# One turned unit for the gate columns, nine-unit modulation periods, and a sigmoid four steps later

### What is the reference?

```python
# first block: the input projection; gts are its last 48 columns (3 gates for each of 16 heads)
z = rms_norm(h) @ w_in                       # 256 x 2048 times 2048 x 4656
u, g_lru, q, kc, vc, ksel, vsel, kw, vw, gts = split(z)
gt = sigmoid(gts).reshape(B, S, G, R, 3)
o = gt[..., 0:1] * o_c + gt[..., 1:2] * o_s + gt[..., 2:3] * o_w
...
f = square(relu(rms_norm(h) @ mlp_w1)) @ mlp_w2
# second block: modulation of layer 0 (shift and scale), and the conv branch of the context
shift, scale, gate = split(silu(c) @ w_mod[l] + b_mod[l])
u = a_conv * sigmoid(b_conv)
```

### What was edited?

The gate columns become one unit that holds all 16 k tiles (768 numbers for each partition), with the weights stationary (48 columns) and 256 tokens moving; its result stands transposed in `zgT`, lies in the place of `modp_a`, and is turned back, copied to `zgt` and flipped in the next stage. The 32 modulation units stand at the 36 full units in periods of nine, two of them together behind every eighth unit of a period and the column steps at steps 4 and 8 of it. ScalarE's sigmoid in the MLP stage goes from side step 0 to side step 4.

```diff
...
             sst = sb("sst", [P, 4, 4, 4], F32, st)
+        zgT = modp_a[0:GATES, 0:SEQ]
         kT = h[:, :, :].rearrange("p b (j t) -> p (b j) t", t=SEQ)
...
+        MOD0_LAST = [9 * (m_ // 2) + (3, 7)[m_ % 2] for m_ in range(MODSS)]
+        MOD0_AT = {}
+        for m_ in range(MODSS):
+            first = 9 * (m_ // 2) + 5 * (m_ % 2)
+            for j in range(4):
+                MOD0_AT.setdefault(min(first + j, MOD0_LAST[m_]), []).append(4 * m_ + j)
+
         def laid(order):
...
         order = []
-        for n in range(40):
-            order += ["in1" if n < 36 else "in1g"] + (["mod0"] if n % 5 < 4 else [])
+        for n in range(37):
+            order += ["in1" if n < 36 else "in1g"] + ["mod0"] * len(MOD0_AT.get(n, ()))
         order += ["in2_0c"] * 5 + ["cmp", "in2_0c", "in2_0c"] * 4 + ["in2_0c"] * 35
...
             return xs[UPC * i:UPC * i + UPC]
+
+        def used(t, x):
+
+            if x.ph.width == CH:
+                return t[:, :, :]
+            return t[:, :, :].rearrange("p a b -> p (a b)")[:, 0:KT * x.ph.width]
...
                                  src[:, 8 * (x.u % 2):8 * (x.u % 2) + 8, :]).then_inc(raw_in[x.slot], 16)
+                elif x.ph.name == "in1g":
+                    sp.dma_start(used(raw[:, x.slot], x).rearrange("p (k n) -> p k n", n=GATES), x.ph.w[:, :, wcols(x.ph, 0)])\
+                      .then_inc(raw_in[x.slot], 16)
                 elif x.ph.kind == "pp":
...
+            def gates_unit(x, A):
+
+                pe.wait_ge(lo_ready, x.s + 1)
+                pe.wait_ge(half_out, x.a - 1)
+                hi_, lo_ = A
+                w = GATES
+                dst = ps[0:w, half(x, 0)[1], 0:SEQ]
+                wh, wl = used(whi[:, x.s % 2], x), used(wlo[:, x.s % 2], x)
+                for k in range(KT):
+                    c_ = slice(k * w, k * w + w)
+                    mm(dst, wh[:, c_], hi_[:, k, :], start=(k == 0), stop=False)
+                    ins = mm(dst, wh[:, c_], lo_[:, k, :], start=False, stop=False)
+                    if k == KT - 1:
+                        ins.then_inc(half_done, 1)
+                    ins = mm(dst, wl[:, c_], hi_[:, k, :], start=False, stop=(k == KT - 1))
                 ins.then_inc(unit_used, 1)
...
                     pe.wait_ge(a_lo, PR["mix1"]["t0"] + 2 * (n + 1))
-                hand_unit(x, AX_)
-                if n % 5 == 4:
-                    pe.wait_ge(ev("modp_in"), n // 5 + 1)
+                hand_unit(x, AX_) if x.ph.name == "in1" else gates_unit(x, AX_)
+                if n - 1 in MOD0_LAST:
+                    pe.wait_ge(ev("modp_in"), MOD0_LAST.index(n - 1) + 1)
                     mod_columns(modp_a, 3)
-                else:
-                    y = MOD0[4 * (n // 5) + n % 5]
+                for y in [MOD0[i] for i in MOD0_AT.get(n, ())]:
                     if y.p == 0:
...
                 pe.wait_ge(a_lo, PR["m2_01"]["t0"] + 8)
+                for b in range(TB):
+                    ins = nc.tensor.transpose(ps[:, 7, b * GATES:b * GATES + GATES], zgT[:, b * P:b * P + P], eye[0:GATES, 0:GATES])
+                ins.then_inc(ev("nsa_gr"), 1)
                 for j in range(8):
...
                 ins.then_inc(ev("nsa_qT"), 1)
-                for b in range(TB):
-                    ins = mm(ps[:, 7, b * GATES:b * GATES + GATES], flip[:, :], zgt[:, b, :], start=True, stop=True)
-                ins.then_inc(ev("nsa_gr"), 1)
                 for half_ in range(2):
...
                     if half_ == 0:
+                        pe.wait_ge(ev("zgt_in"), 1)
+                        for b in range(TB):
+                            ins = mm(ps[:, 7, b * GATES:b * GATES + GATES], flip[:, :], zgt[:, b, :], start=True, stop=True)
+                        ins.then_inc(ev("nsa_gr"), 1)
                         pe.wait_ge(ev("nsa_qc"), 1)
...
                     act.wait_ge(unit_used, x.s - 1)
-                w = x.ph.width
-                A(whi[:, x.s % 2, :, 0:w], raw[:, x.slot, :, 0:w], ACT.Copy).then_inc(hi_ready, 1)
+                A(used(whi[:, x.s % 2], x), used(raw[:, x.slot], x), ACT.Copy).then_inc(hi_ready, 1)
...
             def totals():
...
                 for m_ in range(MODSS):
-                    yield 5 * m_ + 3
+                    yield MOD0_LAST[m_]
                     mod_part(m_, MOD0[4 * m_ + 3], modp_a[:, :], 3)
...
                         A(kdup[b][:, 4 * i:4 * i + 4, 0, :], k4(b, src), ACT.Copy).then_inc(ev("nsa_dup"), 1)
-                yield 1
-                act.wait_ge(ev("nsa_gr"), 1)
+                yield 3
+                act.wait_ge(ev("nsa_gr"), 2)
                 A(gsig[:, :, :], ps[:, 7, 0:TB * GATES].rearrange("p (b n) -> p b n", b=TB), ACT.Sigmoid).then_inc(ev("nsa_gs"), 1)
...
             def context():
...
-                yield 0
+                yield 4
                 act.wait_ge(ev("e_in"), E_IN["u"])
                 A(cb[:, :, :], cb[:, :, :], ACT.Sigmoid).then_inc(ev("e_sqrt"), 1)
-                for n in range(128):
+                for n in range(5, 128):
                     yield n
...
                 dve.wait_ge(hi_ready, x.s + 1)
-                w = x.ph.width
-                V.tensor_tensor(wlo[:, x.s % 2, :, 0:w], raw[:, x.slot, :, 0:w], f32v(whi[:, x.s % 2, :, 0:w]),
+                V.tensor_tensor(used(wlo[:, x.s % 2], x), used(raw[:, x.slot], x), f32v(used(whi[:, x.s % 2], x)),
                                 ALU.subtract).then_inc(lo_ready, 1)
...
-                w = CH if j < 9 else GATES
                 for b in range(TB):
...
                     dve.wait_ge(unit_used, 4 * j + 4) if b else dve.wait_ge(half_done, j + 1)
-                    V.tensor_copy(kept(j)[:, b], ps[:, a % 3, 0:w]).then_inc(half_out, 1)
+                    V.tensor_copy(kept(j)[:, b], ps[:, a % 3, :]).then_inc(half_out, 1)
+
+            def keep_gates(x):
+
+                dve.wait_ge(unit_used, x.s + 1)
+                for b in range(TB):
+                    V.tensor_copy(zgT[:, b * P:b * P + P], ps[0:GATES, half(x, 0)[1], b * P:b * P + P]).then_inc(half_out, 1)
...
             def mod_columns():
...
                 for m_ in range(MODSS):
-                    yield 5 * m_ + 4
+                    yield MOD0_LAST[m_] + 1
                     mod_set(0, m_, m_ + 1)
...
                     beside(n)
+            keep_gates(IN1[-1])
             for hf, hs in enumerate(halves):
...
                 yield 0
+                dve.wait_ge(ev("nsa_gr"), 1)
+                V.tensor_copy(zgt[:, :, :], ps[:, 7, 0:TB * GATES].rearrange("p (b n) -> p b n", b=TB)).then_inc(ev("zgt_in"), 1)
                 for b in range(TB):
...
```

More of the change, by code:

```diff
@@ L522, in kept @@
                 return zq[:, :, (i - 4) * CH:(i - 4) * CH + CH]
-            if i < 9:
-                return zkv[:, :, :, :].rearrange("p b s n -> p b (s n)")[:, :, (i - 6) * CH:(i - 6) * CH + CH]
-            return zgt[:, :, :]
+            return zkv[:, :, :, :].rearrange("p b s n -> p b (s n)")[:, :, (i - 6) * CH:(i - 6) * CH + CH]
         class Beside:
@@ L550, in build @@
                   "nsa_dup", "nsa_dup2", "nsa_w2", "nsa_G", "nsa_qT", "nsa_qc", "nsa_kT",
-                  "nsa_kc", "nsa_gr", "nsa_gs", "blk_ready", "cmp_g", "cmp_o", "cmp_c", "S_psum", "S_sc", "S_max",
+                  "nsa_kc", "nsa_gr", "zgt_in", "nsa_gs", "blk_ready", "cmp_g", "cmp_o", "cmp_c", "S_psum", "S_sc", "S_max",
                   "S_exp", "S_T", "S_PT", "S_pv", "S_o", "gb_in", "post_rms", "post_done", "ctx_in", "fin_ready", "out_done",
@@ L590, in _ @@
                 else:
-                    sp.dma_start(raw[:, x.slot, :, 0:x.ph.width], x.ph.w[:, UK * x.k:UK * x.k + UK, wcols(x.ph, x.col)])\
+                    sp.dma_start(raw[:, x.slot], x.ph.w[:, UK * x.k:UK * x.k + UK, wcols(x.ph, x.col)])\
                       .then_inc(raw_in[x.slot], 16)
@@ L635, in hand_unit @@
                     tt = slice(b * P, b * P + P)
-                    dst = ps[:, bank, 0:w]
+                    dst = ps[:, bank, :]
                     for k in range(UK):
                         kk, nth = UK * x.k + k, UK * x.u + k
-                        mm(dst, hi_[:, kk, tt], whi[:, x.s % 2, k, 0:w], start=(nth == 0), stop=False)
-                        mm(dst, hi_[:, kk, tt], wlo[:, x.s % 2, k, 0:w], start=False, stop=False)
-                        ins = mm(dst, lo_[:, kk, tt], whi[:, x.s % 2, k, 0:w], start=False, stop=(nth == KT - 1))
+                        mm(dst, hi_[:, kk, tt], whi[:, x.s % 2, k, :], start=(nth == 0), stop=False)
+                        mm(dst, hi_[:, kk, tt], wlo[:, x.s % 2, k, :], start=False, stop=False)
+                        ins = mm(dst, lo_[:, kk, tt], whi[:, x.s % 2, k, :], start=False, stop=(nth == KT - 1))
                     if x.u == UPC - 1 and b == 0:
                         ins.then_inc(half_done, 1)
+                ins.then_inc(unit_used, 1)
+            def gates_unit(x, A):
[12 more added lines that the diff above has]
```

(1 more changed line is left out.)

### Where does the old version spend its time?

One profiled execution on the slowest core, in us unless ns is written; L12 is line 12 of the kernel. 1 busy time (PEld: TensorE's weight loads), 2 busy tenths in 40 slices (PEclk: granted clock), 3 DMA queues, 4 the chain that ended last, 5 costly groups with the idle time before them and its releaser, 6 DMA issues.

```text
span 2905.1 us, 32293 instructions
## 1 busy us (share of the span) xinstructions
PE 2795.1 (96%) x13403; PEld 2188.4 (75%) x13403; DVE 1680.8 (58%) x1906; ACT 1237.5 (43%) x1493; POOL 316.7 (11%) x260
## 2 busy tenths in 40 slices
PE   4999899999979999999999999999999999999998
PEld 3777788888857777777777787887778788777776
DVE  3545455655545556555444564558885654678754
ACT  3444224544443333333343443444555444444543
POOL 1000100000013000000000020024200011312001
PEclk9999799999989999999999999999999999999999
DMA  6877466446577776676777666565444655553453
GB/s 217 282 252 265 153 210 207 152 145 244 189 245 255 277 243 233 234 248 219 270 250 240 231 212 218 202 231 166 153 134 170 206 185 196 169 168 131 163 172 129
DMA packets 292353, 600.29 MB, mean 207 GB/s; under 512 B 12482, under 2 KB 19210, under 8 KB 290032
## 3 DMA queue, kind: packets, MB, share of 16 engines
q1 hardware_dynamic: 278272, 545.69, 55.6%
q0 software_dynamic: 10960, 49.10, 4.7%
q10 hardware_dynamic: 2976, 3.45, 0.4%
HBM read 585.02 MB, written 13.17 MB: 206 GB/s over the span
## 4 chain that ended last, share of the span: by engine, by line
PE 61%; DVE 7%; ACT 2%; DMA 1%; issue 1%; POOL 0%; ACTq 0%; POOLq 0%; DVEq 0%
PE ps L639 17%; PE ps L641 17%; PE ps L640 17%; DVE wlo L1793 3%; PE ps L650 2%; DVE bvx L2314 2%; ACT whi L1229 1%; PE ps L1043 1%; PE ps L1061 1%; DVE ex L2294 0%; PE ps L1130 0%; PE ps L1154 0%; PE ps L621 0%; PE ps L863 0%; DMA h_d<-h 0%
## 5 line engine op out<-in xcount | busy, mean ns | idle before, releaser
L1793 DVE TENSOR_TENSOR wlo<-raw,whi 128x2048 fp32r<-128x2048 f32 x420 | 973.9, 2319 | 996.2 <-ACT whi L1229 995.4
L1229 ACT ACTIVATE whi<-raw 128x2048 fp32r<-128x2048 f32 x420 | 797.4, 1899 | 1376.6 <-PE ps L641 1165.6
L639 PE MATMUL ps<-whi,ay_hi 128*128 128x512 f32 x1728 | 689.9, 399 | 12.3 <-DVE wlo L1793 8.1
L639 PE MATMUL ps<-whi,ax_hi 128*128 128x512 f32 (+1 forms) x1632 | 652.6, 400 | 25.0 <-DVE wlo L1793 22.7
L641 PE MATMUL ps<-whi,ay_lo 128*128 128x512 f32 x1728 | 675.0, 391 | 0.0
L640 PE MATMUL ps<-wlo,ay_hi 128*128 128x512 f32 x1728 | 674.4, 390 | 0.0
L641 PE MATMUL ps<-whi,ax_lo 128*128 128x512 f32 (+1 forms) x1632 | 637.0, 390 | 0.0
L640 PE MATMUL ps<-wlo,ax_hi 128*128 128x512 f32 (+1 forms) x1632 | 636.1, 390 | 0.0
L639 PEld LDWEIGHTS ps<-whi,ax_hi 128*128 128x128 f32 x1632 | 310.8, 190 | 134.1 <-issue 59.2
L639 PEld LDWEIGHTS ps<-whi,ay_hi 128*128 128x128 f32 x1728 | 325.4, 188 | 94.3 <-issue 14.5
L641 PEld LDWEIGHTS ps<-whi,ay_lo 128*128 128x128 f32 x1728 | 325.1, 188 | 69.4
(11 more groups left out here) (475 smaller groups left out, 1998.1 us busy)
## 6 DMA issues: line engine op xcount, KB each, us to landing
raw<-in_w_in_dram SPq DMA_DIRECT2D x208, 1024.0 KB, 5.1
raw<-in_mlp_w_dram SPq DMA_DIRECT2D x128, 1024.0 KB, 6.4
raw<-in_w_mod_dram SPq DMA_DIRECT2D x96, 1024.0 KB, 7.4
raw<-in_w_out_dram SPq DMA_DIRECT2D x64, 1024.0 KB, 5.1
raw<-in_ple_gate_dram SPq DMA_DIRECT2D x16, 1024.0 KB, 5.1
z2c<-zsc POOLq DMA_DIRECT2D x13, 512.0 KB, 3.3
h<-in_x_dram POOLq DMA_DIRECT2D x2, 2048.0 KB, 10.7
G<-bias_d ACTq DMA_DIRECT2D x4, 768.0 KB, 6.3
```

The costliest lines, as they stand in the source:

```text
L639: mm(dst, hi_[:, kk, tt], whi[:, x.s % 2, k, 0:w], start=(nth == 0), stop=False)
L1229: A(whi[:, x.s % 2, :, 0:w], raw[:, x.slot, :, 0:w], ACT.Copy).then_inc(hi_ready, 1)
L1793: V.tensor_tensor(wlo[:, x.s % 2, :, 0:w], raw[:, x.slot, :, 0:w], f32v(whi[:, x.s % 2, :, 0:w]), ALU.subtract).then_inc(lo_ready, 1)
```

### How fast was the old version?

| | us |
|---|---|
| median of three runs (lowest, highest) | 2902.8 (2900.07, 2904.63) |
| profiled execution | 2906.91, its span 2905.1 |
| TensorE busy | 2795.1 (96%) |
| VectorE, ScalarE, GpSimd busy | 1680.8, 1237.5, 316.7 |
| granted TensorE clock, mean | 0.988 |
| clock from 250 to 302 us; 302 to 308; 308 to 333 | 1.00; 0.81; 0.50 |
| load rate from 90 to 130 us (share of the DMA engines) | 295 GB/s (0.88) |
| ScalarE's idle time ahead of the sigmoid in the MLP stage (until the load of `cu` landed) | 20.59 |
| clock from 826 to 832 us; 832 to 838; 838 to 850 | 1.00; 0.73; 0.50 |

### What did the forecast say?

TensorE was taken to bound both changed places, except where it waits. Net -13.6 us at the projection's end, +8 for the pairs and -12.3 for the sigmoid sum to -17.9 us: 2885 us, range 2877 to 2894.

### Faster or slower?

Change in run time: -0.29%.

The changed kernel takes 2896.07 us (2892.64 to 2899.89), the kernel before in the same rounds 2902.80 (2900.07 to 2907.09): ratio 0.9971 with a 95% interval of 0.9961 to 0.9980. It is faster by 0.29%, 6.7 us by the medians, where 17.9 us were forecast, and the time lies 2.1 us above the range. The two traced executions differ by more, 2905.1 - 2894.3 = 10.8 us of span, since the one of before was 4.1 us above its kernel's median.

A forecast was written before the change was run, and what follows sets the result against it.

The forecast's parts named there:

- The turned unit and the end of the projection: End of the first projection: last full unit to next projection falls from 40.5 to 21.8 us; net -13.6 us.
- The pairs: First projection, units behind two modulation units standing together: four waits for late loads, 2 us each, +8 us.
- The sigmoid: MLP stage: with the sigmoid four steps later, the load-bound unit starts at about 843.9 instead of 856.15: -12.3 us.
- The strongest way to the other side: Pairs starve queue (+20 us), gate unit at half clock (+5.5), sigmoid's load 12 us later: about 2914 us; slower given 0.02.

### Why was the prediction wrong in size?

The direction was right; 17.9 us were forecast and 6.7 measured. The measured gain is the sigmoid's. With ScalarE's sigmoid alone moved four steps later the kernel took 0.9967 of the time before (9.6 us less, by the interval 6.4 to 12.5), and with everything but that move 0.9991 (2.6 us less, 0 to 5.2). The turned gate unit saves its time, but the pairs of modulation units that came with it give most of it back.

Two steps of the prediction failed. It priced each wait behind a pair at its own length, 8 us in all, and put the slow matmuls behind a wait at nothing; with them the pairs cost 14.0 us in the changed kernel's trace. And it ended the sum for the sigmoid at the fifth unit of the MLP stage, 12.3 us ahead, where 9.4 us were left two units on. By the trace the forecast falls short by 3.4 us in the projection, where some smaller gains make up for part of the pairs, and by 2.9 us in the sigmoid, and 0.8 us come on top between the two. That is 5.5 of the 11.2 us that are missing; the other 5.7 us the traces can't place.

**The turned unit and the end of the projection: right.** The prediction put the way from the end of the last full unit to the next projection at 21.8 us instead of 40.5. The trace has 22.0. That it is so close is in part luck: the idle boundary took 7.1 us where 7.5 were forecast and the turning 8.5 instead of 8.8, and a column step of 0.8 us, which the prediction had moved ahead, still stands behind the last full unit. It put the 48 matmuls at half of the distance of 512 columns, 5.5 us; they stand 0.114 us apart and take 5.5 us. The Trainium skill ("TensorE: Matmul & The Clock Gate", section "Wait — 56ns, not 53.3ns?") states a distance of the columns over 2.4 GHz plus about 2.5 ns, an estimate of 0.109 us for 256 columns; by that rule the unit would take 5.2 us, and the trace's 0.114 is 5% over it. Of the 18.5 us saved, four modulation units of 1.0 us moved ahead, so 14.5 us are net (13.6 forecast). No run has the turned unit without the new periods. The nearest is the changed kernel with the loads in another order, told below, in which no wait for weights is left: from the first unit of the projection to the start of the next it took 281.7 us, where the kernel before took 294.1, 12.4 us less.

**The pairs: right in kind, short by the clock.** The prediction had the load behind a pair released one unit and two products before its use, and put four waits at 8 us. They measured 1.92, 3.17, 2.06 and 2.02 us, 9.2 in sum. What it left out is what follows a wait. Behind three of the four the granted clock fell from 2.4 to 1.2 GHz (0.68, 0.57 and 0.67 on the mean of the 4 us around them), and the 24 matmuls behind took 6.95 instead of 5.35 us from first to last: 3 x 1.6 = 4.8 us more. So the pairs cost 14.0 us in this execution, not 8, against the 14.5 of the turned unit. Two more kernels with the same projection were traced. With the sigmoid put back the waits came to 8.2 us and two units ran slow, 11.4 us in all; with the sigmoid one step earlier it was 8.0 us and one unit, 9.6 us. So the waits are steady, and the slow matmuls add 1.6 to 4.8 us by execution. The trace of before had the same effect in plain sight, where the row after the wait of 16.41 us shows matmuls at the half clock; I counted it there and not behind the short waits. The Trainium skill says on the same page (section "The HAM clock gate (the 'warmup' mystery)") that "the default state is throttled, and activity releases the throttle"; the six drops in these three traces, each behind 1.87 to 3.17 us of idleness, agree, and the six waits of 1.78 to 2.11 us behind which the clock stayed at 1.00 show that not each of them brings one. What else of the projection differs, 1.7 us in the changed kernel's favour (2.2 us ahead where 14.5 - 14.0 = 0.5), is in smaller waits and side work, and was not taken apart.

That it was the place of these loads that made the waits was tested by giving the load of the second modulation unit its place behind that of the next full unit, with TensorE's order untouched. The waits for weights went to zero, the clock stayed at 1.00 through the projection, and the kernel took 0.9946 of the time before. The DMA engines moved 274 GB/s from 100 to 200 us, against 257 in the changed kernel, so their rate was not the limit.

**The sigmoid: its first 12 us right, then 3 lost.** The prediction let the fifth unit of the MLP stage start 12.3 us earlier, held up by a load of 13.8 us. It starts 12.6 us earlier, counted from the start of the stage, and that load takes 13.8 us again. The step that failed is to end the sum there. The wait of 4.37 us in front of this unit is again followed by the half clock: 6.88 instead of 5.35 us, 1.5 us. And ScalarE's sigmoid now comes so late that GpSimd, which waits 18.95 us for it, takes the squares of the first MLP chunk only after the product with it; TensorE waits 1.62 us for them. With the sigmoid one step earlier that wait was gone. Two units on, 9.4 of the 12.6 us are left.

**The rest.** In the traces: 5.6 us were forecast for the projection and 2.2 came; 12.3 for the sigmoid and 9.4 came. Another 0.8 us lie between the two: the first unit of the next projection still met the half clock in the kernel before (24 matmuls in 6.09 us) and not in the changed one (5.34). That makes 12.4 us at the seventh unit of the MLP stage. Behind it the lead falls by 1.6 us, to 10.8, in code that is the same in all six kernels and took between 2031.1 and 2039.7 us in the six traces. The remaining 4.1 us to the measured 6.7 are the traced execution of before, which was that much above its median. Why it was, stays open. Against a median of 2904.88 us in the later rounds of the kernel before, the ratio of 0.9971 is 8.4 us.

**The range.** It ended at 2894, and the measured median is 2896.07. With the projection and the sigmoid as the traces have them the sum would have been 12.4 us, or 2890 us, which is inside the range; it takes the 5.7 us that aren't placed to leave it. The strongest way to the other side had the pairs at 5 us each, 20 in all. They came to 9.6 to 14.0, the gate unit ran at the full clock, and the load behind the sigmoid did not come later.

### What carries over to other kernels?

A ring of buffers passes on the order of its users: ask of each load which entry frees its slot, and how long before its use. Two light entries in a row (here modulation products of 1 us that free nothing early) shorten that distance for the heavy one behind them; its load can stand ahead of the second light one's in the list, with the engine's order left alone. And price a wait of TensorE of a few microseconds with the slow matmuls behind it, as a range: here a wait of 1.8 to 3.2 us cost 1.6 us more in six cases of twelve, and which ones differed from one execution to the next. Read such a cost from more than one traced execution before it goes into a sum.

When a late input holds up an in-order engine, moving the work behind it back frees that engine, but an engine that waits for its result (here GpSimd) is held for longer: look at what stands behind it there before choosing the step.

### What did the hardware show that was not expected?

- Waits within a dense stream of matmuls, in three traces of the same projection: behind those of 1.87, 2.02, 2.06, 2.37, 2.44 and 3.17 us the 24 matmuls took 6.93 to 6.97 us, and behind those of 1.78, 1.80, 1.82, 1.92, 1.98 and 2.11 us 5.35 to 5.39. The length alone doesn't tell them apart, as 1.87 and 2.11 show. In the kernel before with the sigmoid alone moved, one unit (at 224.01 us) ran at 6.92 us behind a wait of only 1.08 us for a column step.
- The first unit of the next projection met the half clock in every trace but the changed kernel's: 6.09 us in the kernel before, 6.95 with the sigmoid alone moved, 6.24 with it put back, 6.19 with it one step earlier, 7.31 with the other load order, and 5.34 in the changed kernel. In all of them but the last it started 8.8 us after TensorE had begun to turn the context, and 8.5 us after in the changed kernel, and the idleness before the turning was the same 7.1 us in the four kernels with the turned unit (5.6 in the other two). So 2.0 us of what the load order gained were lost there, and neither the idleness nor the moment of arrival tells why.
